# Memory cross-attention: scores two steps ahead, first scores before the last query unit, output units begun with two of four slices

## The edit

The scores of step i + 2 are issued ahead of the turn of step i, and the values of step i - 1 follow in the same iteration. The scores and peaks of steps 0 and 1 stand ahead of the last query unit (j == 3), and the transposes of V move from behind the third query unit to behind the second (`if j == 1`). The first two output units are each made as two units of two slices: both first halves, then values(7), then both second halves. The functions peak, share, turn_over and values only move; scores waits for its own head pair.

```diff
             kept_q, v_made = {}, {}
+            scored, made_exp, scaled, turned, kept, split = {}, {}, {}, {}, {}, {}
+
+            def scores(i):
...
-                    me.pe.wait_ge(sem["act_step"], max(kept_q[3], v_made[3], kept.get(i - 4, 0)))
+                    me.pe.wait_ge(sem["act_step"], max(kept_q[2 * pr + 1], kept.get(i - 4, v_made[i % 4])))
...
             for j in range(4):
+                if j == 3:
+                    for i in range(2):
+                        scores(i)
+                        peak(i)
                 done = first_two[j] if j < 2 else unit(me, wcols(a["x_wq"], l, 0, KD, j * P), KD, xs, j % 2)
...
-                if j == 2:
+                if j == 1:
                     for h in range(4):
...
-            for i in range(8 + 2):
-                if i < 8:
-                    scores(i)
-                    peak(i)
-                if 1 <= i < 9:
-                    share(i - 1)
-                    turn_over(i - 1)
-                if i >= 2:
-                    values(i - 2)
-            ready = [split[3], split[3], split[7], split[7]]
+            for i in range(8):
+                share(i)
+                if i < 6:
+                    scores(i + 2)
+                turn_over(i)
+                if i < 6:
+                    peak(i + 2)
+                if i >= 1:
+                    values(i - 1)
+
+            def mixed(k):
+                return R[:, 4 + k, :], R[:, 16 + k, :]
+            for j in range(2):
+                unit(me, wcols(a["x_wo"], l, 0, 2, j * P), 2, mixed, j, ready=[split[3]] * 2, end=False)
+            values(7)
             for j in range(KD):
-                done = unit(me, wcols(a["x_wo"], l, 0, 4, j * P), 4, lambda k: (R[:, 4 + k, :], R[:, 16 + k, :]), j % 2,
-                            ready=ready if j == 0 else None)
+                if j < 2:
+                    done = unit(me, wcols(a["x_wo"], l, 2 * P, 2, j * P), 2, lambda k: mixed(2 + k), j,
+                                ready=[split[7]] * 2, begin=False)
+                else:
+                    done = unit(me, wcols(a["x_wo"], l, 0, 4, j * P), 4, mixed, j % 2)
                 added = me.tick("dve_step")
```

More of the change, by code:

```diff
@@ L866, in values @@
                     me.dve.tensor_tensor(lo, o, hi.bitcast(F32), ALU.subtract).then_inc(sem["dve_step"], 1)
-            for i in range(8 + 2):
-                if i < 8:
-                    scores(i)
-                    peak(i)
-                if 1 <= i < 9:
-                    share(i - 1)
-                    turn_over(i - 1)
-                if i >= 2:
-                    values(i - 2)
-            ready = [split[3], split[3], split[7], split[7]]
-            for j in range(KD):
-                done = unit(me, wcols(a["x_wo"], l, 0, 4, j * P), 4, lambda k: (R[:, 4 + k, :], R[:, 16 + k, :]), j % 2,
-                            ready=ready if j == 0 else None)
+            for j in range(4):
+                if j == 3:
+                    for i in range(2):
+                        scores(i)
+                        peak(i)
+                done = first_two[j] if j < 2 else unit(me, wcols(a["x_wq"], l, 0, KD, j * P), KD, xs, j % 2)
+                kept_q[j] = me.tick("act_step")
+                if me.act:
+                    me.act.wait_ge(sem["unit_done"], done)
+                    me.act.activation(Qx[:, j, :], G[:, j % 2, :], ACT.Copy).then_inc(sem["act_step"], 1)
+                me.bank_freed[j % 2] = ("act_step", kept_q[j])
+                if j == 1:
+                    for h in range(4):
+                        flipped = me.tick("pe_step")
+                        if me.pe:
+                            me.pe.wait_ge(sem["act_step"], kept_kv[4 + h])
+                            for b in range(2):
+                                last = me.pe.transpose(Q[:, h, b * P:(b + 1) * P],
+                                                       Vr[:, h // 2, h % 2 * MEM + b * P:h % 2 * MEM + (b + 1) * P],
+                                                       M["ident"])
+                            last.then_inc(sem["pe_step"], 1)
+                        v_made[h] = me.tick("act_step")
+                        if me.act:
+                            me.act.wait_ge(sem["pe_step"], flipped)
+                            me.act.activation(Vn[:, h, :, :], Q[:, h, 0:MEM].rearrange("p (b f) -> p b f", b=2),
+                                              ACT.Copy).then_inc(sem["act_step"], 1)
```

## The program it belongs to

```python
def memory_cross_attention(x, mem, wq, wkv, wo):
    B, S, _ = x.shape                      # 1, 512, 1024
    M = mem.shape[1]                       # 256
    q = (x @ wq).reshape(B, S, X_HEADS, X_HEAD_DIM)        # 4 heads of 128
    k, v = jnp.split(mem @ wkv, 2, axis=-1)
    k = k.reshape(B, M, X_HEADS, X_HEAD_DIM)
    v = v.reshape(B, M, X_HEADS, X_HEAD_DIM)
    s = jnp.einsum('bqhd,bmhd->bhqm', q, k).astype(jnp.float32) / math.sqrt(X_HEAD_DIM)
    p = jax.nn.softmax(s, axis=-1)
    o = jnp.einsum('bhqm,bmhd->bqhd', p.astype(v.dtype), v)
    return o.reshape(B, S, X_WIDTH) @ wo
...
    for l in range(DEPTH):
        ...
        x = layer_norm(ALPHA * x + h, ln1_g[l], ln1_b[l])
        h = memory_cross_attention(x, mem, x_wq[l], x_wkv[l], x_wo[l])
        x = layer_norm(ALPHA * x + h, ln2_g[l], ln2_b[l])
```

## The kernel as it stood

| what | before |
|---|---|
| median of 3 runs (lowest to highest) | 3973.7 us (3967.43 to 3981.86) |
| the profiled execution: time, span | 3972.05 us, 3970.2 us |
| granted TensorE clock over the span | 0.954 of full |
| busy over the span | PE 91%, DVE 43%, ACT 26%, POOL 47% |
| last matmul of the last query unit, first layer, starts | 619.57 us |
| first scores to first output matmul, first layer | 620.65 to 653.95 us |
| granted clock, 620 to 665 us | 1.00 |
| granted clock, 1725 to 1771 us (second layer) | 0.92 |
| one half-size (128x512) weight split on POOL | 0.61 us the cast, 1.27 to 1.29 us the subtraction |
| an output unit of 12 matmuls | 2.8 us (653.95, 656.75, ...) |

### Its profile

How to read it: one execution, slowest core, us unless ns; L and a number is a source line. 1 busy time by engine, 2 the same in 40 slices (tenths; PEclk the granted TensorE clock), 3 DMA queues, 4 the chain that set the end, 5 groups by cost and what they waited for, 6 DMA issues and landing times.

```text
span 3970.2 us, 43969 instructions
## 1 busy us (share of the span) xinstructions
PE 3627.1 (91%) x17537; PEld 2804.4 (71%) x17537; DVE 1697.9 (43%) x2437; ACT 1013.3 (26%) x1955; POOL 1861.6 (47%) x1218
## 2 busy tenths in 40 slices
PE   7899987999989998879998799999899989989998
PEld 5677765787766776758776576776688757757886
DVE  3454434756234544246562454233633143225332
ACT  1244213312033342232121454233210023212011
POOL 3334462565633435525555243433466533345664
PEclk8999999999989999999999799999899989989998
DMA  4111231655321222216553122221233322122332
GB/s 125 54 54 54 86 100 48 182 172 162 98 60 55 59 59 83 83 54 185 170 159 86 43 72 59 70 59 52 84 96 91 90 65 63 40 77 74 96 90 69
DMA packets 578690, 345.13 MB, mean 87 GB/s; under 512 B 15935, under 2 KB 561976, under 8 KB 578488
## 3 DMA queue, kind: packets, MB, share of 16 engines
q1 hardware_dynamic: 574541, 337.34, 29.2%
q10 hardware_dynamic: 3947, 4.99, 0.4%
HBM read 340.14 MB, written 2.14 MB: 86 GB/s over the span
## 4 chain that ended last, share of the span: by engine, by line
PE 79%; DVE 8%; ACT 5%; POOL 3%; issue 2%; DMA 2%; SPq 0%; ACTq 0%; POOLq 0%; DVEq 0%
PE gemm L215 21%; PE gemm L216 20%; PE gemm L217 20%; PE outs L296 6%; PE scores L296 5%; POOL w_low L202 2%; PE gemm L252 1%; DMA w_raw<-in_f_w_up 1%; PE scores L1414 1%; PE gemm L253 1%; PE gemm L254 1%; POOL w_high L200 1%; DVE work L1403 1%; ACT tiles L630 1%; DVE tiles L525 1%
## 5 line engine op out<-in xcount | busy, mean ns | idle before, releaser
L200 POOL CAST w_high<-w_raw 128x1024 fp32r<-128x1024 f32 (+3 forms) x585 | 551.0, 942 | 1999.8 <-PE gemm L217 1573.5
L202 POOL TENSOR_TENSOR w_low<-w_raw,w_high 128x1024 fp32r<-128x1024 f32 (+3 forms) x585 | 1236.8, 2114 | 46.8
L215 PE MATMUL gemm<-x_high,w_high 128*128 128x512 f32 x2584 | 1044.7, 404 | 65.6 <-POOL w_low L202 45.9
L216 PE MATMUL gemm<-x_low,w_high 128*128 128x512 f32 x2584 | 1021.8, 395 | 0.0
L217 PE MATMUL gemm<-x_high,w_low 128*128 128x512 f32 x2584 | 1021.1, 395 | 0.0
L215 PEld LDWEIGHTS gemm<-x_high,w_high 128*128 128x128 f32 x2584 | 495.3, 192 | 187.7 <-POOL w_low L202 62.4
L215 PE MATMUL gemm<-split_tiles,w_high 128*128 128x512 f32 (+1 forms) x1456 | 574.1, 394 | 25.1 <-DVE split_tiles L535 9.5
L217 PEld LDWEIGHTS gemm<-x_high,w_low 128*128 128x128 f32 x2584 | 493.6, 191 | 107.9
L216 PEld LDWEIGHTS gemm<-x_low,w_high 128*128 128x128 f32 x2584 | 494.6, 191 | 103.2 <-issue 3.4
L216 PE MATMUL gemm<-split_tiles,w_high 128*128 128x512 f32 (+1 forms) x1456 | 564.4, 388 | 0.0
L217 PE MATMUL gemm<-split_tiles,w_low 128*128 128x512 f32 (+1 forms) x1456 | 563.9, 387 | 0.0
(11 more groups left out here) (344 smaller groups left out, 3680.5 us busy)
## 6 DMA issues: line engine op xcount, KB each, us to landing
w_raw<-in_mod_w SPq DMA_DIRECT2D x96, 512.0 KB, 3.7
w_raw<-in_mlp_w SPq DMA_DIRECT2D x96, 512.0 KB, 4.0
w_raw<-in_w_in SPq DMA_DIRECT2D x88, 512.0 KB, 3.8
w_raw<-in_f_w_up SPq DMA_DIRECT2D x88, 512.0 KB, 5.0
w_raw<-in_e_w_in SPq DMA_DIRECT2D x48, 512.0 KB, 3.9
w_raw<-in_o_w_in SPq DMA_DIRECT2D x30, 512.0 KB, 3.9
w_raw<-in_w_branch SPq DMA_DIRECT2D x48, 256.0 KB, 2.7
w_raw<-in_mlp_w SPq DMA_DIRECT2D x32, 384.0 KB, 3.2
```

The costliest lines, as they stand in the source:

```text
L200: me.pool.tensor_copy(WH[:, h, 0:n], W32[:, s, 0:n]).then_inc(sem["pool_done"], 1)
L202: me.pool.tensor_tensor(WL[:, h, 0:n], W32[:, s, 0:n], WH[:, h, 0:n].bitcast(F32), ALU.subtract).then_inc(sem["w_split"], 1)
L215: me.pe.matmul(o, wh, hi, start=begin and k == 0, stop=False)
L216: me.pe.matmul(o, wh, lo, start=False, stop=False)
```

## On the chip

The kernel needs nearly the same time, 0.26% less.

| | before | changed |
|---|---|---|
| median of the timed runs (14 each) | 3973.05 us | 3963.82 us |
| lowest to highest | 3965.5 to 3981.86 us | 3954.39 to 3968.51 us |
| ratio, 95% interval | | 0.9974, 0.9964 to 0.9984 |
| the profiled execution: time, span | 3972.05, 3970.2 us | 3965.73, 3963.9 us |
| granted clock over the span | 0.954 | 0.953 |

The change made the kernel 0.26% faster. The two profiled executions cannot be compared by their ends. The last matmul of the second query unit, ahead of which nothing of the change stands, starts at 604.54 us before and at 601.69 us after, so 2.8 us of the difference arise in code that did not change. So I compare the stage itself: from the first matmul of the third query unit to the first matmul behind the norm that follows the attention.

The account below looks back on a forecast made before the run. No engine is full; a loop of waits between engines bounds each attention step. Gains of 1.1, 2.4 and 0.7 us less 0.6 us net 3.6 us a layer, 7 us in all, giving 3966 us, range 3955 to 3977.

Parts of the forecast that it names:

- The sum: Both attention stages, one per layer: all gains less the cost for split weights, net 3.6 us a layer, 7 us in all.
- The step is a loop through program order: Attention loop: a cycle through VectorE, TensorE and ScalarE holds each step at 3.85 us, saving 1.1 us over four steps.
- First scores ahead of the last query unit: Stage start: first two peaks and table load hidden, V transposes inside TensorE's wait for weights; about 2.4 us more.
- The halved output units: Stage end: split units hide about 0.7 us of tail, against about 0.6 us for late split weights.
- The clock as the way to slower: Half output units: TensorE starved of split weights, denser matmuls lower the granted clock; 3986 us, chance of slower 0.08.

## Afterwards

### Why the prediction was right, and where one of its steps missed

The prediction was 3966 us, within 0.3% of before; measured were 3963.82 us, ratio 0.9974. The outcome has this main cause: the memory cross-attention, one stage in each of two layers, became 3.9 us shorter (83.7 to 79.8 us), 7.8 us in all. It comes from an early start of the softmax steps and a shorter step, and the halved output units take 2 us of it back per layer. The sum came out close partly by luck, since errors in its terms cancelled.

**The step is a loop through program order: right, its gain undersized by nearly half.** I said that running scores two steps ahead would not free TensorE, because VectorE then scales the next probabilities only behind its subtraction for the values of the step before, and that a step would fall from 4.12 to 3.85 us. It fell to 3.71. The link that was too long is the one from the start of the subtraction to the next scaling: I counted 0.45 us, the trace shows 0.34. The other links came as counted, and with the 0.45 they add up to 3.83 and not 3.85. And five steps have full length, not four, so the term was 5 x 0.41 = 2.0 us and not 1.1. With the old order of the loop put back alone, the turns (TensorE's transposes of the scaled probabilities) stood 4.12 us apart and the stage was 2.45 us longer. The loop itself was shown by breaking it: with VectorE's scaling placed ahead of its subtraction for the values, the turns came 2.25 to 2.59 us apart, the stage fell to 72.1 us and the kernel took 3946.5 us, ratio 0.9937 to before. So it was VectorE's place in the queue that held TensorE, not work of any engine.

**First scores ahead of the last query unit: right in its way, its size depends on the loop.** I had 2.4 us a layer, with the V transposes inside the wait for weights. From before to changed, the first turn came 4.01 us closer to the last query matmul, for 0.88 us more work among the query units, and the second turn 1.36 us closer to the first: 4.5 us together. This is not the worth of the early scores alone. With the first scores and peaks and the V transposes put back, in the new loop, the stage was 3.24 us longer, of which 1.28 us stood at the lower level of the clock, so 1.96 us at the upper. In the old loop the early scores shortened the part from the third query unit to the second turn by 4.1 us (20.01 to 15.93). The two parts of the change save partly the same time, and my sum took them as separate.

**The halved output units: the step that failed.** I gave them 0.7 us of hidden tail less 0.6 us for split weights. There was no tail to hide. In the kernel before, both last value products ran back to back, and two slices of the first output unit covered the last subtraction, which ended at 655.06 us, 0.37 us ahead of the slice that needs it. With half units placed ahead of the last values, the second halves waited 1.02 us for that subtraction, and the next unit 0.77 us for weights, since the kernel has two slots for split weights. From the last turn to the last output matmul the changed kernel takes 2.08 us more. With the output units made whole again and nothing else changed, both waits were gone and the stage was 1.8 us shorter. The prediction priced what the split would add and did not ask what the old order already covers.

**The sum.** Per layer: -2.0 (steps), -4.5 (from the third query unit to the second turn), +2.1 (tail), +0.5 (norm, where the clock is down for longer): -3.9 us, against the predicted -3.6. The first two terms were 3.0 us too small together, the tail was off by 2.2 us the other way, and the norm had no term.

**The clock as the way to slower: not seen for this change.** I named starved split weights and a lower granted clock as the way to 3986 us. The weights did cost 0.77 us a layer. The mean granted clock over the timed runs was 0.956 for the changed kernel and 0.9555 for the one before, so no run shows that this denser schedule lowers it, and the 3986 us were a guess that no row prices.

**What stays open.** Two stages give 7.8 us, which is a ratio of 0.998. The medians of the two series fell by 9.2 and 12.4 us (ratios 0.9974 and 0.9967), so 1.4 to 4.6 us more may have been gained elsewhere, or be scatter; the part ahead of the first of these stages alone ended anywhere from 603.1 to 609.3 us in the eight profiles, and no run here separates it. And whole output units shorten both stages by 1.8 us, yet the kernel took 3962.93 us against 3959.94 us of the changed one on the same chip, with a granted clock lower by 0.0025. By the scatter of the timed runs such a clock goes with some 5 us of the 6.6 us that are missing. This is a correlation; why whole units should have the lower clock was not tested.

### What to carry to other kernels

Before moving work to hide a latency, look whether the old order has an idle row at that place at all. When producers run further ahead, write down the new order of each engine's queue and follow the longest cycle through it: here one move of a scaling ahead of a subtraction shortened the stage by 7.7 us, the whole change by 3.9 us. And judge a change of a few microseconds by the stage, at a known clock, and by repeated timings of the whole besides; here the two did not agree for one of the edits.

### What the runs showed of the hardware

**A tiny VectorE instruction can wait for a GpSimd subtraction.** With whole output units GpSimd subtracts 512 columns during the peak of the third step (and of the first), with halved ones 256. Timeline of all engines, output units whole, then the changed kernel:

```profile
623.04 1.27 POOL L202 TENSOR_TENSOR w_low<-w_raw,w_high 128x512 fp32r<-128x512 f32 x1
623.11 0.69 DVE L784 TENSOR_REDUCE stats<-scores 128x2 f32<-128x512 f32 x1 [4.05 <-PE scores L296]
...
623.84 0.50 DVE L786 TENSOR_SCALAR stats<-stats 128x2 f32<-128x2 f32 x1
```

```profile
618.62 0.73 POOL L202 TENSOR_TENSOR w_low<-w_raw,w_high 128x256 fp32r<-128x256 f32 x1
...
619.63 0.17 DVE L786 TENSOR_SCALAR stats<-stats 128x2 f32<-128x2 f32 x1
```

The same scaling of 128x2 numbers takes 0.50 us when it starts under GpSimd's subtraction, which ends at 624.31, and 0.17 us otherwise; the long one ends at 624.34, just behind it. The scaling of the probabilities for the second turn stands behind it on VectorE, so this is the 0.33 us by which the second turn is later with whole units. The reduction that runs beside the subtraction takes 0.69 us, and as much where none runs. The Trainium skill, "SBUF — State Buffer", section "Who interferes with whom", states that a tensor_scalar can enter a mode that takes the port pair shared with GpSimd, that the engine that comes second is then blocked and not slowed, and that tensor_reduce does not contend on trn2. By that rule the long row is a block up to the end of the subtraction, and the trace agrees with 0.03 us between the two ends.

**The mean clock differs between runs with no change of code.** Timed runs of one and the same changed kernel went from 3954.39 us at a clock of 0.959 to 3968.51 us at 0.953. This spread of 14 us is larger than the gain of the change.
